# Toeplitz matrices built by matmuls instead of copies, with a new order of the setup work

**Profiler page.** The page is one execution under the profiler, slowest core; times in us unless marked ns, Lnnn a source line. Parts: engine busy times, 40 slices in busy tenths (PEclk is TensorE's granted clock), DMA queues, the critical chain, the costliest instruction groups (busy, mean ns, idle before and its releaser), DMA issues.

```text
span 1996.6 us, 25669 instructions; the slowest of 8 cores (1976.8 to 1996.6 us)
## 1 busy us (share of the span) xinstructions
PE 1756.5 (88%) x9568; PEld 853.7 (43%) x9568; DVE 870.5 (44%) x1464; ACT 483.5 (24%) x714; POOL 95.4 (5%) x175
## 2 busy tenths in 40 slices
PE   1222798788999998999999999999999999999997
PEld 1222344444444444444445454444444444444443
DVE  5794145665544422223567653321243113321377
ACT  5326166423554311111017110011100110011011
POOL 0000000000000000000000000000000000000011
PEclk9965799999998999999999999999999999999999
DMA  6887622568654789667625687475444653274645
GB/s 167 198 148 97 138 90 43 100 114 154 129 108 109 147 192 212 137 141 154 155 57 100 114 141 137 80 137 96 85 106 66 111 98 85 43 125 69 144 75 94
DMA packets 45912, 234.35 MB, mean 117 GB/s; under 512 B 5472, under 2 KB 9952, under 8 KB 21392
## 3 DMA queue, kind: packets, MB, share of 16 engines
q0 software_dynamic: 24624, 171.45, 49.4%
q1 hardware_dynamic: 21168, 61.26, 10.6%
HBM read 378.84 MB, written 24.12 MB: 202 GB/s over the span
## 4 chain that ended last, share of the span: by engine, by line
PE 73%; DVE 12%; DMA 6%; issue 5%; ACT 4%; DVEq 0%; SPq 0%; ACTq 0%; POOLq 0%
PE bank L478 67%; DVE s_arena L875 7%; PE bank L539 3%; DMA s_arena<-spill 2%; DMA s_arena<-w_u 2%; PE bank L575 1%; DVE s_stat L888 1%; DMA spill<-s_arena 1%; DVE s_arena L1069 1%; DVE s_rstat L1145 1%; DVE s_arena L883 1%; DVE s_arena L880 1%; PE bank L573 1%; PE bank L485 1%; DMA s_arena<-w_ada 1%
## 5 line engine op out<-in xcount | busy, mean ns | idle before, releaser
L478 PE MATMUL bank<-s_arena 128*128 128x512 bf16 x6688 | 1464.2, 381 | 19.9 <-DVE s_arena L875 16.3
L478 PEld LDWEIGHTS bank<-s_arena 128*128 128x128 bf16 x6688 | 654.8, 98 | 804.7 <-issue 36.0
L875 DVE TENSOR_TENSOR s_arena<-s_arena 128x512 f32<-128x512 f32 (+11 forms) x368 | 290.5, 802 | 67.5 <-DMA s_arena<-spill 28.6
L875 DVE TENSOR_TENSOR s_arena<-bank,s_arena 128x512 f32<-128x512 f32 (+2 forms) x208 | 144.5, 712 | 247.1 <-PE bank L478 227.7
L844 ACT ACTIVATE s_modbc<-bank 128x512 bf16<-128x512 f32 x128 | 76.7, 600 | 701.5 <-PE bank L478 677.3
L875 DVE TENSOR_TENSOR s_arena<-s_modbc 128x512 bf16<-128x512 bf16 x128 | 54.4, 425 | 327.5 <-ACT s_modbc L844 324.4
L875 DVE TENSOR_TENSOR s_arena<-s_arena,bank 128x512 f32<-128x512 f32 x64 | 44.0, 687 | 243.4 <-ACT s_arena L826 136.3
L539 PE MATMUL bank<-s_arena 128*128 128x512 bf16 x512 | 120.0, 393 | 20.3 <-DMA s_arena<-w_u 14.5
L485 PE MATMUL bank<-s_identb,s_arena 128*128 128x128 bf16 x384 | 32.6, 253 | 68.3 <-ACT s_arena L670 68.3
L826 ACT ACTIVATE s_arena<-bank 128x512 f32<-128x512 f32 x64 | 38.1, 597 | 202.3 <-PE bank L478 178.8
L539 PEld LDWEIGHTS bank<-s_arena 128*128 128x128 bf16 x512 | 50.6, 101 | 81.2 <-issue 28.6
(11 more groups left out here) (112 smaller groups left out, 804.4 us busy)
## 6 DMA issues: line engine op xcount, KB each, us to landing
s_arena<-w_ff POOLq DMA_DIRECT2D x64, 1024.0 KB, 10.5
s_arena<-w_adh POOLq DMA_DIRECT2D x32, 1024.0 KB, 12.3
s_arena<-w_ada POOLq DMA_DIRECT2D x16, 1024.0 KB, 20.2
s_arena<-x_own SPq DMA_DIRECT2D x16, 1024.0 KB, 15.6
s_arena<-x_prev SPq DMA_DIRECT2D x8, 1024.0 KB, 7.7
s_arena<-w_gb POOLq DMA_DIRECT2D x8, 1024.0 KB, 10.3
spill<-s_arena SPq DMA_DIRECT2D x32, 256.0 KB, 4.8
s_arena<-w_vg POOLq DMA_DIRECT2D x8, 1024.0 KB, 9.7
```

Of the source, the lines that this page charges most:

```text
L478: ins = e.matmul(bk[:, 0:ncol], lhsT=lhs(kc), rhs=rhs(kc), start=(kc == 0), stop=(kc == nk - 1))
L875: return e.tensor_tensor(out=out, in0=a, in1=b, op=op)
```

**Old kernel.**

| what | value |
|---|---|
| time, median of 3 (lowest, highest) | 1998.93 us (1996.63, 2002.64) |
| profiled execution, its time | 1998.18 us |
| its span on the slowest core | 1996.6 us |
| spans of the eight cores | 1976.8 to 1996.6 us |
| PE, DVE, ACT busy, share of the span | 88%, 44%, 24% |
| mean granted TensorE clock, slowest core | 0.956 |

**Task.**

```python
mod = (silu(c) @ w_ada + b_ada)[:, None, :]
sh1, sc1, g1, sh2, sc2, g2 = jnp.split(mod, 6, axis=-1)
h = layernorm(x) * (1 + sc1) + sh1
proj = h @ w_in                       # u_ssm 1024 | u_pool 1024 | g_a 2048 | g_b 2048
# u_ssm: 64 groups of 16 channels; every group has 64 complex states
# a = exp(lam * exp(log_dt)), bb = f(lam, a) * b
# x_t = a * x_(t-1) + bb u_t ;  y_t = Re(c x_t) + d_skip * u_t
y_a = (gelu(y) @ w_val) * sigmoid(gelu(y) @ w_gate)
y_b = pool_branch(u_pool)
merged = sigmoid(g_a) * y_a + sigmoid(g_b) * y_b
x = layernorm(ALPHA * x + g1 * (merged @ w_out))
h = layernorm(x) * (1 + sc2) + sh2
x = layernorm(ALPHA * x + g2 * (square(relu(h @ w_ff1)) @ w_ff2))
```

**Patch.**

- The copies and the zeroing of `Tsb` are gone. A strip `shift` holds zeros and a 16x16 identity; for each group of four, eight matmuls (`tz`) shift the lag kernels into their place in a bank, and ScalarE copies the bank to `Tsb`. `Tsb` and `Kb` now have the group outside.
- `mint`, `lag` and `tz` come later in the order, behind `ada` 2, 3 and `ada` 4, 5.
- `part` 0, 1 and 2 do the first 12 of 16 matmuls of the first four u tiles in banks 0 to 3, four as soon as each quarter of scale and shift is applied; fills among them use banks 4 to 7.
- All own rows are transposed by the end of the first half of u of the previous rows, and the scans begin after two tiles of own u instead of four.
- VectorE's setup is reordered: its table products lie among the row statistics. Small loads change places in the SyncE queue.

```diff
-    o += [("mint", r, g8) for r in range(2) for g8 in range(4)]
-    o += [("ada", 2), ("ada", 3)] + [("lag", i) for i in range(16)]
-    o += [("ada", i) for i in range(4, 8)]
-
-    o += [("u", 0, 0, j) for j in range(8)]
-    for j in range(8):
-        o += [("u", 0, 1, j)]
-        if j in (0, 2, 4, 5):
-            o += tp(1, {0: 0, 2: 1, 4: 2, 5: 3}[j])
+    o += [("ada", 2), ("ada", 3)] + [("mint", r, g8) for r in range(2) for g8 in range(4)]
+    o += [("part", 0), ("ada", 4), ("ada", 5)] + [("lag", i) for i in range(16)] + [("tz", i) for i in range(16)]
+    o += [("part", 1), ("ada", 6)] + tp(1, 0) + [("ada", 7), ("part", 2)] + tp(1, 1)
+
+    for n2 in range(2):
+        for j in range(8):
+            o += [("u", 0, n2, j)]
+            if n2 == 0 and 1 <= j <= 6:
+                o += tp(1, j + 1)
...
             o += [("u", 1, n2, j)]
-            if n < 4:
-                o += tp(1, 4 + n)
-            elif n >= 4:
-                b, r = (n - 4) // 2, (n - 4) % 2
-                if r == 0:
-                    o += [("ug", 0, b)]
-                else:
-                    o += [("s", 0, b), ("r2", 0, b)]
+            b, r = n // 2 - 1, n % 2
+            if b >= 0 and r == 0:
+                o += [("ug", 0, b)]
+            elif b >= 0:
+                o += [("s", 0, b), ("r2", 0, b)]
             n += 1
...
+    if k == "part":
+        return [("u", 0, name[1] // 2)]
...
+    partial = range(order.index(("part", 0)), order.index(("u", 0, 0, 4)))
...
+        if i in partial:
+            banks = [4 + nxt["own"] % 4]
+            nxt["own"] += 1
...
+                elif kind == "tz":
+                    i = name[1]
+                    if i == 0:
+                        e.wait_ge(shift_done, 1)
+                    if i % 2 == 0:
+                        e.wait_ge(lag_copied, i + 2)
+                        e.wait_ge(*gone(("lag", i)))
+                        e.wait_ge(*gone(("lag", i + 1)))
+                    bk = take(name).rearrange("p (g n) -> p g n", g=4)
+                    for k in range(8):
+                        ins = e.matmul(bk[:, :, 16 * k:128], lhsT=shift[0:16, 128 - 16 * k:256 - 16 * k], rhs=Kb[0:16, 4 * i:4 * i + 4, 0:128 - 16 * k], start=(k == 0), stop=(k == 7))
+                    filled_by(ins, name)
...
+                elif kind == "part":
+                    g = name[1]
+                    w = units(name, wk)[0]
+                    for j in range(4):
+                        bk = take(("u", 0, 0, j)) if g == 0 else bf32(("u", 0, 0, j))
+                        for kc in range(4 * g, 4 * g + 4):
+                            e.wait_ge(mod_done, 8 * g + kc % 4 + 1)
+                            e.matmul(bk, lhsT=hpT[:, kc, j * 128:(j + 1) * 128], rhs=w[:, kc % 8, :], start=(kc == 0), stop=False)
...
-                    if own and j == 0 and q == 0:
-                        e.wait_ge(t_in, 128)
...
+                elif kind == "tz":
+                    i = name[1]
+                    e.wait_ge(*full(name))
+                    emptied_by(e.activation(out=Tsb[:, 4 * i:4 * i + 4, :].rearrange("p g n -> p (g n)"), in_=bf32(name), func=AF.Copy), name)
+                    if i == 7:
                         write_row(1, 0)
+                    elif i == 15:
                         write_row(1, 1)
...
+            for j in range(4, 8):
+                norm_stats(0, j)
+                cprod(j - 4, Rm[0], Rm[1], bb, 9, 8, gh[0], False, rm_done)
+                norm_scale(0, j)
...
-            e.memset(Tsb, 0.0).then_inc(tz_done, 1)
...
-            for i in range(8, 16):
-                e.wait_ge(*gone(("lag", i)))
-            e.wait_ge(tz_done, 1)
-            for k in range(8):
-                n = 128 - 16 * k
-                dma(Tsb[16 * k:16 * k + 16, 16 * k:128, :], Kb[0:16, 0:n, :], t_in)
```

More of the change, by code:

```diff
@@ L73, in fill_order @@
         o += [("up", k8, 0)]
-        if k8 in (0, 2):
-            o += [("ug", 0, 6 + k8 // 2)]
+        if k8 == 0:
+            o += [("ug", 0, 7)]
         o += [("up", k8, 1), ("upt", k8)]
-        if k8 in (0, 2):
-            o += [("s", 0, 6 + k8 // 2), ("r2", 0, 6 + k8 // 2)]
+        if k8 == 0:
+            o += [("s", 0, 7), ("r2", 0, 7)]
         if k8 % 2 == 0 and k8 > 0:
@@ L157, in psum_plan @@
     mixed = range(order.index(("ug", 0, 0)), order.index(("zt", 7)) + 1)
+    partial = range(order.index(("part", 0)), order.index(("u", 0, 0, 4)))
     nxt = {"all": 0, "main": 0, "own": 0}
     for i, name in enumerate(order):
-        if name[0] in ("x", "r2"):
+        if name[0] in ("x", "r2", "part") or name[:3] == ("u", 0, 0) and name[3] < 4:
+            if name == ("part", 0):
+                for j in range(4):
+                    f = ("u", 0, 0, j)
+                    pre[f] = [held[j]] if held[j] else []
+                    count[j] += 1
+                    place[f] = (j, count[j])
+                    held[j] = f
             continue
-        if name[0] == "s":
+        if i in partial:
+            banks = [4 + nxt["own"] % 4]
+            nxt["own"] += 1
+        elif name[0] == "s":
             banks = [4, 5]
@@ L318, in build @@
         MinT = carve(72 * KB, 16 * KB, BF16).rearrange("p (g r m) -> p g r m", g=32, r=2)
-        Tsb = carve(88 * KB, 16 * KB, BF16).rearrange("p (n g) -> p n g", g=64)
+        Tsb = carve(88 * KB, 16 * KB, BF16).rearrange("p (g n) -> p g n", g=64)
         Cre = carve(104 * KB, 9 * KB, BF16).rearrange("p (g n) -> p g n", g=32)
@@ L340, in build @@
         skip = carve(189 * KB - 256, 256, F32)
-        Kb = carve(0, 16 * KB, BF16).rearrange("p (n g) -> p n g", g=64)
-        Kb2 = Kb.rearrange("p n (q t) -> p q t n", t=2)
+        Kb = carve(0, 16 * KB, BF16).rearrange("p (g n) -> p g n", g=64)
+        Kb2 = Kb.rearrange("p (q t) n -> p q t n", t=2)
+        shift = carve(16 * KB, 512, BF16)
         Ddiag = carve(190 * KB, 4 * KB, F32).rearrange("p (g o) -> p g o", g=64)
@@ L415, in build @@
         lag_copied = sem("lag_copied")
-        tz_done = sem("toeplitz_zeroed")
-        t_in = sem("toeplitz_in")
+        shift_done = sem("shift_done")
         mod_done = sem("mod_done")
@@ L532, in pe_program @@
                     src = HT if own else hpT
-                    bk = take(name)
-                    for kc in range(16):
+                    begun = not own and n2 == 0 and j < 4
+                    bk = bf32(name) if begun else take(name)
+                    for kc in range(12 if begun else 0, 16):
                         if own and n2 == 0 and j % 4 == 0:
@@ L568, in pe_program @@
                     if (b, g2) == (0, 0):
-                        e.wait_ge(t_in, 128)
+                        for i in range(16):
+                            e.wait_ge(*gone(("tz", i)))
                     bk = take(name)
@@ L574, in pe_program @@
                         e.matmul(o, lhsT=X[pr, 1, gi, :], rhs=Cimn[pr, 4 * b + gi, 16:144], start=False, stop=False)
-                        ins = e.matmul(o, lhsT=UgT[b % 2][:, 2 * gi + g2, :], rhs=Tsb[:, :, 8 * b + 2 * gi + g2], start=False, stop=True)
+                        ins = e.matmul(o, lhsT=UgT[b % 2][:, 2 * gi + g2, :], rhs=Tsb[:, 8 * b + 2 * gi + g2, :], start=False, stop=True)
                     filled_by(ins, name)
@@ L722, in act_program @@
             fun(m8, den, AF.Exp)
+            fun(LT[1], LT[1], AF.Exp)
             write_row(0, 0)
@@ L725, in act_program @@
             fun(cos1, tA, AF.Sin, scale=-SIN_SCALE, bias=HALF_PI)
[L726 to L729, removed]
+            fun(tse, fre, AF.Sin, scale=SIN_SCALE)
+            fun(tce, fim, AF.Sin, scale=-SIN_SCALE, bias=HALF_PI)
             fun(LT[2], LT[0], AF.Sin, scale=SIN_SCALE)
             fun(LT[3], LT[4], AF.Sin, scale=-SIN_SCALE, bias=HALF_PI)
+            write_row(0, 1)
             ng = 0
@@ L754, in act_program @@
                     e.activation(out=Kb2[0:16, 4 * (i // 2):4 * (i // 2) + 4, i % 2, 16:128], in_=ps[0:16, PLACE[name][0], :].rearrange("p (g n) -> p g n", g=4)[:, :, 16:128], func=AF.Copy).then_inc(lag_copied, 1)
-                    if i == 15:
+                elif kind == "tz":
[3 more added lines that the diff above has]
+                    if i == 7:
                         write_row(1, 0)
+                    elif i == 15:
                         write_row(1, 1)
@@ L769, in act_program @@
                         turns(0)
-                    if (own, n2, j) == (1, 0, 2):
+                    if (own, n2, j) == (1, 0, 1):
                         table(0)
@@ L896, in norm_scale, with given @@
                 ts(nmr[:, j:j + 1], mv[:, j, 0:1], rstd[:, j:j + 1], -1.0, ALU.mult, ALU.mult).then_inc(nm_ready, 1)
-            e.wait_ge(vec_in, 32)
+            def given(n):
+                e.wait_ge(fun_done, n)
+            e.wait_ge(vec_in, 16)
             ask(e.tensor_copy(out=cT, in_=cT))
             e.wait_ge(lam_in, 16)
-            answer()
-            e.tensor_copy(out=cb[:], in_=cact).then_inc(cast_done, 1)
```

(102 more changed lines are left out.)

**Outcome.** Run time went down by 0.7%.

The kernel with the change took 1984.19 to 1987.25 us; the ratio to the kernel before is 0.993, 95% interval 0.9908 to 0.9951, some 14 us, where 33 us were forecast. In some executions the cores of one die, or of a pair, showed a lower granted clock than the others; the ratios leave out the executions with a slow die but not all of those with a slow pair, and profiles are quoted only where the cores kept their clock.

What follows compares the result with a forecast made beforehand. Loads were taken to bind before full u, the state scans behind own u, and TensorE after that; 37 us saved, less 4 us for row waits and scan lead, gave 1966 us, range 1948 to 1985.

Steps and rivals of the forecast that it cites:

- the sum: Setup through early pooling input: full u 20 us earlier with 10 us of work done, 37 us saved, 4 us taken off.
- the full u of the previous rows starts at 195 us: End of the setup: loads bind, remaining bytes land near 190 us, and full u starts 20 us earlier than 215.57 us.
- the shift matmuls cost nothing on a TensorE that idles there anyway: Setup before u of the previous rows: 128 added matmuls, estimated at 30 us at low clock, fit into TensorE's idle time.
- 10 us of waits for own rows: Within the four shortened u tiles: three row pairs need load, statistics, cast and copy, allowed 10 us of waits.
- the scans set the pace: Behind the start of own u: one tile per 9.68 us; eight tiles and two u tiles' lead make 87 us.
- the point at 387.62 us: Second modulation fill of the pooling input, at 387.62 us in the kernel before, claimed to come near 350 us.
- the 260 us of the sum: Start of own u, after u of the previous rows and the waits for own rows, claimed near 260 us.
- what follows is bound by TensorE and moves up whole: Everything after the point at 387.62 us: bound by TensorE, so it starts earlier by the full saving.
- The way to the other side: Setup: shift matmuls, sixth modulation matrix, second w_u slice and row pairs chain serially, 45 us over allowance; 2010 us, slower 0.05.

**Why the prediction was wrong: the size of the gain, and its source.**

The forecast was 1966 us, 33 us less than before; the kernel took about 1985 us, 14 us less. The direction was right. The sum was not, and the 14 us come mostly from a term that it didn't hold.

**The cause of what was measured.** Half of the gain or more is the layout of the Toeplitz tile: the 64 matmuls that read it on a full TensorE took 375 ns each with columns 128 bytes apart and 235 ns with the columns side by side. With these reads alone put back to the old stride the ratio to the kernel before went from 0.993 to 0.9965, 7 us of 14, and the mean span of the cores rose by 7.8 of the 9.8 us that the change had taken off it. Some 5 us more are the scans, which begin behind two tiles of own u: with them put back behind four the ratio was 0.9956. The differences are near the width of the intervals (0.9908 to 0.9951 with the change, 0.9949 to 0.9982 and 0.9936 to 0.9975 without the one and the other), but the trace bears both out, by some 10 us in the stage that holds the matmuls and by 4.3 us at the end of the pooling input. That leaves about 2 us for the new setup and its order of rows, if the shares add, which no run tested; the forecast had its 33 us from setup, rows and scans together.

At the point by which the sum had saved 37 us, the second modulation fill of the pooling input, nothing was saved: it started at 387.62 us before and at 387.45 us after on the slowest core, at 382.0 and 385.2 us in the mean of the cores. What the setup could have given was lost to the shift matmuls and to the own rows: with the rows' transposes moved three or four tiles later, and nothing else, the kernel took 1966.23 us, and with seven of eight shift matmuls left out 1966.32 us. That both meet the forecast figure is chance, for they hold the 7 us of the layout, which was not in the sum.

**Forecast: the full u of the previous rows starts at 195 us.** It started at 216.6 us, mean of the cores; before the change it was 209.9 us, with 10 us more of its work to do. The step that failed is that the shift matmuls cost nothing on a TensorE that idles there anyway. Their price was right, 28.49 us for an estimate of 30 us, at a granted clock of 0.53, close to the lower of the two levels (1.2 GHz of 2.4). But they ran from 165.51 to 194.00 us on the chain, because VectorE's tables and the load for `ada` 5, the sixth modulation fill, come before them and all of u behind them. With seven of eight left out, u started 18.1 us earlier and the kernel took 1966.32 us. TensorE had idled in that stretch for want of data; work that waits for the same data doesn't fill the idle time, it comes after it.

**Forecast: 10 us of waits for own rows.** TensorE idled 19.38 us before them on the slowest core (1.28, 4.01 and 14.09 us). I had counted the links of one row and not the place where the rows begin: ScalarE casts own row 0 only behind its eighth copy of a shift fill, at 180.82 us, and row 1 behind the sixteenth, at 195.90 us. From there the load of a row may start only when the row two places ahead of it has been cast, and one of these loads took 14.32 us of the chain. With `ada` 6, whose end frees the slot for the second w_u slice, drawn ahead of the shift fills, u started 7.6 us earlier and the scans 1.1 us later: the rows were the last to end, and a wait removed ahead of them became a longer wait for them.

**Forecast: the scans set the pace, a tile each 9.68 us, and the point at 387.62 us comes near 350 us.** The pace held, 9.69 us (321.36 less 311.67). The point came at 387.45 us on the slowest core, because own u began some 32 us later than the 260 us of the sum (192 matmuls in one run from 260.62 us, of which nine tiles of 3.45 us still belong to the previous rows: near 292 us); from there it took 96 us where the sum had 87. Yet at this point eight scan tiles were done where seven had been, and the pooling input ended 5.8 us earlier (452.7 and 446.9 us, mean of the cores). Moved alone into the kernel before, the earlier scans gained nothing (ratio 1.0017), and there own rows were still being made between them: the scans are worth something only where the rows are done before.

**Forecast: what follows is bound by TensorE and moves up whole.** It does: own rows transposed later brought the scans forward by 15.1 us and the mean span by 16.9 us. But a stage bound by TensorE is also one where each nanosecond of a matmul counts, and the change touched one group there: its diff turned the axes of the Toeplitz tile. The sum has no term for it. The page before has the group in its chain (line 575, 1%), and 375 ns stood beside 230 ns for matmuls of the same columns in the lines around it.

A page of the Trainium skill bears on it: SBUF — State Buffer, in its section "Door 1: The DMA port swizzle", states that accesses within one line of 16 bytes keep full bandwidth and that each crossing into another line is penalised. A stride of 128 bytes crosses with each column, and the trace agrees in direction: 375 against 235 ns. The page gives no size for a matmul.

**The way to the other side.** The prediction named a serial chain of shift matmuls, sixth modulation matrix, second w_u slice and row pairs, 45 us longer than allowed, and 2010 us. The chain did form, but it was some 32 us longer at the start of own u, and its middle link, the wait for w_u, was covered by the rows: with that wait removed the rows ended no earlier.

**What stays open.** What the new setup alone is worth was not measured cleanly: the run with both the layout and the early scans undone also made the copies slow. In the stage of the pooling output the change also lost something. The stage is 219.7 us before, 213.6 us after, and 223.6 us with the old stride of reads, and of its seven intervals from fill to fill only the first differs between the kernel before and the old stride, 28.2 against 31.9 us. There TensorE now stands still for 1.57 to 1.60 us on every core, ahead of the first own output fill; core 0, before and after:

```profile
487.82 0.21 PE L573 MATMUL bank<-s_arena 64*128 64x128 bf16 x1
```

```profile
489.40 0.21 PE L605 MATMUL bank<-s_arena 64*128 64x128 bf16 x1 [1.58 <-issue]
```

Behind it the granted clock was 0.70 (488 to 493.4 us) and 0.86 (to 506 us), where before it had been 1.00. At this place the change waits for each of the 16 copies of the shift fills, `for i in range(16): e.wait_ge(*gone(("tz", i)))`, in place of a single wait for the DMA copies. That these waits are the cause is argued and not shown, for no run took them out.

**What to carry to other kernels.**

Idle time on an engine is free only for work whose inputs are ready in it; ask of each added instruction which of its inputs comes last and what waits behind it. Where several chains meet at one point, find the one that ends last with a run that moves only the meeting point: here the transposes of six rows, placed three or four tiles later, were worth more than the whole change. And read a diff for changed strides: a tile whose axes are turned changes the time of its readers, far from the stage that the change is about.

**What the runs showed of the hardware that I had not expected.**

- A matmul of 128 columns in bf16 took 235 ns with its moving columns side by side and 375 ns with them 128 bytes apart (means of 64; granted clock over 470 to 720 us 0.95 and 0.94).
- A ScalarE copy of 128x512 from PSUM to bf16 took 0.60 us into whole rows; sixteen of them, with each element 128 bytes from the last, kept ScalarE busy for 36.9 us, 2.3 us each (2.73 us from start to end of one, for they overlap).
- In each of the pairs of cores 0/1, 2/3, 4/5 and 6/7 one core came later to its first w_u slice: before, u of the previous rows began at 214.4 us (mean) on cores 1, 3, 4, 7 and at 205.3 us on cores 0, 2, 5, 6, and their mean spans were 1992.8 and 1979.8 us. With the change the two halves (0, 3, 4, 7 and 1, 2, 5, 6) differ by 4.4 us at this point and by 6.5 us in span. The slower half gained more, so the time of the slowest core fell by more than the mean of the cores, 14 against 9.8 us.
